# First feed-forward's down part in groups of three, four and four pairs of chunks, with the products and vector work at the seam reordered

**Profile.** The page is one execution under the profiler, slowest core; times in us unless marked ns, Lnnn a source line. Parts: engine busy times, 40 slices in busy tenths (PEclk is TensorE's granted clock), DMA queues, the critical chain, the costliest instruction groups (busy, mean ns, idle before and its releaser), DMA issues.

```text
span 1249.5 us, 14380 instructions; the slowest of 8 cores (1238.6 to 1249.5 us)
## 1 busy us (share of the span) xinstructions
PE 1201.2 (96%) x5597; PEld 995.3 (80%) x5597; DVE 802.6 (64%) x886; ACT 502.0 (40%) x631; POOL 387.4 (31%) x236
## 2 busy tenths in 40 slices
PE   7999999999999969999999999899999999999996
PEld 5878888888888758888888888888877887878875
DVE  4766565556555468877777388751255565799877
ACT  4533333333334244343325326210143444657654
POOL 4545545546546233535211700101223213000000
PEclk9999999999999979999999999999999999999998
DMA  8655434545343599687742012105244564799993
GB/s 273 200 160 194 156 139 144 173 164 191 131 152 108 182 270 272 185 225 192 197 111 70 19 52 84 35 1 168 84 137 155 185 183 132 239 301 346 335 317 133
DMA packets 61011, 212.26 MB, mean 170 GB/s; under 512 B 7300, under 2 KB 7684, under 8 KB 50960
## 3 DMA queue, kind: packets, MB, share of 16 engines
q1 hardware_dynamic: 59632, 206.53, 52.9%
q10 hardware_dynamic: 1312, 4.81, 1.2%
HBM read 179.02 MB, written 32.24 MB: 169 GB/s over the span
## 4 chain that ended last, share of the span: by engine, by line
PE 82%; DVE 7%; DMA 6%; ACT 2%; POOL 2%; issue 1%; SPq 0%; DVEq 0%
PE banks L1074 10%; PE banks L1075 10%; PE banks L1076 10%; PE banks L408 8%; PE banks L410 7%; PE banks L409 7%; PE banks L741 6%; PE banks L743 6%; PE banks L744 6%; DMA mixer<-in_w_own 5%; PE banks L1650 2%; DVE x_transposed L376 2%; POOL segments L229 2%; PE banks L402 1%; PE banks L1658 1%
## 5 line engine op out<-in xcount | busy, mean ns | idle before, releaser
L229 POOL TENSOR_TENSOR segments<-raw,segments 128x1024 fp32r<-128x1024 f32 x25 | 69.6, 2796 | 226.7 <-ACT segments L224 193.6
L787 POOL TENSOR_TENSOR segments<-sums,segments 128x512 fp32r<-128x512 f32 x60 | 88.0, 1478 | 145.3 <-ACT segments L780 145.3
L1074 PE MATMUL banks<-x_transposed,segments 128*128 128x512 f32 x320 | 124.5, 389 | 0.0
L1075 PE MATMUL banks<-x_transposed,segments 128*128 128x512 f32 x320 | 124.5, 389 | 0.0
L1076 PE MATMUL banks<-x_transposed,segments 128*128 128x512 f32 x320 | 124.5, 389 | 0.0
L224 ACT CAST segments<-raw 128x1024 fp32r<-128x1024 f32 x56 | 58.3, 1048 | 130.5 <-DMA raw<-in_w_split 82.2
L408 PE MATMUL banks<-x_transposed,segments 128*128 128x512 f32 (+1 forms) x256 | 99.2, 387 | 10.8 <-DVE x_transposed L846 9.2
L1074 PE MATMUL banks<-mixer_parts,segments 128*128 128x512 f32 x240 | 95.3, 397 | 11.5 <-ACT mixer L935 7.9
L754 DVE SCALAR_TENSOR_TENSOR x_and_later<-banks,x_and_later 128x512 f32<-128x512 f32 x112 | 76.0, 686 | 47.0 <-PE banks L744 46.8
L409 PE MATMUL banks<-x_transposed,segments 128*128 128x512 f32 (+1 forms) x256 | 97.3, 380 | 0.0
L410 PE MATMUL banks<-x_transposed,segments 128*128 128x512 f32 (+1 forms) x256 | 97.3, 380 | 0.0
(11 more groups left out here) (274 smaller groups left out, 2861.7 us busy)
## 6 DMA issues: line engine op xcount, KB each, us to landing
mixer<-in_w_own SPq DMA_DIRECT2D x36, 1024.0 KB, 17.1
raw<-in_w_split SPq DMA_DIRECT2D x57, 512.0 KB, 3.9
mixer<-in_w_ffn SPq DMA_DIRECT2D x42, 512.0 KB, 6.2
own_weights<-in_w_own SPq DMA_DIRECT2D x12, 1024.0 KB, 17.0
h_sums<-mixer SPq DMA_DIRECT2D x11, 1024.0 KB, 4.2
d_sums<-mixer SPq DMA_DIRECT2D x11, 1024.0 KB, 5.4
raw<-in_w_ffn SPq DMA_DIRECT2D x20, 512.0 KB, 4.2
own_weights<-h_sums SPq DMA_DIRECT2D x39, 256.0 KB, 4.8
```

What stands on the lines that cost most here:

```text
L229: nc.gpsimd.tensor_tensor(lo, raw[n % 2], hi, ALU.subtract).then_inc(w_split, 1)
L787: nc.gpsimd.tensor_tensor(lo, src, hi, ALU.subtract).then_inc(sem("f_split"), 1)
L1074: nc.tensor.matmul(bank, wh[:, c], BH[j][:, k, :], start=first, stop=False, skip_group_check=True)
L1075: nc.tensor.matmul(bank, wh[:, c], BL[j][:, k, :], start=False, stop=False, skip_group_check=True)
```

**Old kernel.**

| | before |
|---|---|
| time, median of 3 (lowest to highest) | 1253.06 us (1250.78 to 1253.72) |
| the profiled execution's own time | 1251.24 us |
| its span, slowest of 8 cores | 1249.5 us (cores 1238.6 to 1249.5) |
| TensorE matmul busy | 1201.2 us, 96% of the span |
| VectorE busy | 802.6 us, 64% |
| ScalarE busy | 502.0 us, 40% |
| GpSimd busy | 387.4 us, 31% |
| chain that ended last | PE 82%, DVE 7%, DMA 6% |

**Computes.**

```python
D_MODEL, SEQ, FFN_HIDDEN = 1024, 1024, 2816

def swiglu(x, wg, wu, wd):
    return (jax.nn.silu(x @ wg) * (x @ wu)) @ wd

x = layer_norm(DEEPNORM_ALPHA * x + 0.5 * swiglu(x, ffn_wg[0], ffn_wu[0], ffn_wd[0]), ln_g[0], ln_b[0])
mix = token_mix(x, ...)
#   in token_mix: qk_a = silu(causal_conv(qk_a, conv_w, conv_b)), then mlstm_chunkwise(q_a, k_a, ...)
```

**Patch.** It does these things:

- The 11 pairs form three groups (3, 4, 4) instead of four (2, 3, 3, 3), so there are 21 steps with 84 `down_evac` instead of 28 with 112. The 77 units and their matmuls stay.
- Units 0 to 3 are loaded before the store of the last pair's weight sums; the store of the last hidden sums comes behind unit 31 instead of unit 13.
- TensorE does the first half of the first down step before the last `S4` product and the second half after it.
- ScalarE casts unit 2 alone before its last copy, and in every pair copies before it applies the SiLU of quadrant 0.
- VectorE's last hidden products and sums are dealt out among the `down_evac` of the first steps; the hidden sums of pair 0 come later; among the first 14 units every odd one from 3 on is split by GpSimd.
- In the mLSTM's preparation the last half convolution of the keys comes before the first two `p_vector` instead of after them.

```diff
--- before.py
+++ after.py
@@ -570,16 +570,16 @@
                     load_raw(sp, 2 * i + 3, 0)
                     load_raw(sp, 2 * i + 3, 1)
                 load_down(sp, i)
+            for n in range(4):
+                load_unit(sp, n)
             store_down(sp, FI - 1)
-            for n in range(14):
+            for n in range(4, 32):
                 load_unit(sp, n)
             store_hidden(sp, FI - 1, 0)
             store_hidden(sp, FI - 1, 1)
-            for n in range(14, 24):
-                load_unit(sp, n)
             load(sp, B_V0)
             load(sp, B_V0 + 1)
-            for n in range(24, 48):
+            for n in range(32, 48):
                 load_unit(sp, n)
             load(sp, B_V0 + 2)
             load(sp, B_V0 + 3)
@@ -589,11 +589,9 @@
 
 
         T1, T2, T3, T4 = range(7, 11)
-        HD_ORDER = [(0, j) for j in (S1, S3, S2, S4)]
+        HD_ORDER = []
         for _i in range(1, FI):
-            if _i > 1:
-                HD_ORDER += [(_i - 1, j) for j in (S1, S3, S2, S4)]
-            HD_ORDER += [(_i - 1, j) for j in (T1, T3, T2, T4)]
+            HD_ORDER += [(_i - 1, j) for j in (S1, S3, S2, S4, T1, T3, T2, T4)]
         HD_ORDER += [(FI - 1, j) for j in (T1, T3, T2, T4, S1, S3, S2, S4)]
         HD_AT = {product: n for n, product in enumerate(HD_ORDER)}
 
@@ -634,12 +632,12 @@
 
 
 
-        GROUPS = [range(0, 2), range(2, 5), range(5, 8), range(8, 11)]
+        GROUPS = [range(0, 3), range(3, 7), range(7, 11)]
         STEPS = [(A11, A11), (S2, T2), (S3, T3), (A22, T4), (S1, T1), (A12, A12), (S4, A22)]
         UNITS = [(g, j, i) for g, pairs in enumerate(GROUPS) for j in range(7) for i in pairs]
         N_UNITS = len(UNITS)
         UNIT_AT = {unit: n for n, unit in enumerate(UNITS)}
-        UNIT_POOL = [n for n in range(N_UNITS) if n % 3 == 2]
+        UNIT_POOL = [n for n in range(N_UNITS) if (n % 2 == 1 and n > 1 if n < 14 else n % 3 == 2)]
         H_AT = {A22: 0, A12: 1, S3: 2, A11: 3, S1: 4, S2: 5, S4: 6}
         D_AT_SUM = {T4: 0, T2: 1, T1: 2, T3: 3}
         SLOTS = [(RING, XR, 2048 * k) for k in range(7)] + [(G2, G2R, 2048 * k) for k in range(6)]
@@ -696,6 +694,10 @@
             if n in UNIT_POOL:
                 return sem("dn_lo_pool"), UNIT_POOL.index(n) + 1
             return sem("dn_lo"), n + 1 - sum(m < n for m in UNIT_POOL)
+
+        def step_lo(k):
+
+            return [n for n, (g, j, _) in enumerate(UNITS) if 7 * g + j == k and n not in UNIT_POOL]
 
         def unit_lo(dve, n):
             hi, lo, plain = unit_slot(n)
@@ -920,7 +922,6 @@
             b_lo(dve, A22, 1)
             b_lo(dve, S3, 0)
             b_lo(dve, S3, 1)
-            hidden_sum(dve, 0, S1, S3, S2, S4)
 
         def copy(act, s, m):
 
@@ -990,10 +991,10 @@
                 a_lo(pool, u, S4)
                 if i < FI - 1:
                     a_lo(pool, g, S1, S2, A22, S3)
-            unit_lo_pool(pool, range(27))
+            unit_lo_pool(pool, range(35))
             lo_mix(pool, B_V0)
             lo_mix(pool, B_V0 + 1)
-            unit_lo_pool(pool, range(27, 51))
+            unit_lo_pool(pool, range(35, 51))
             lo_mix(pool, B_V0 + 2)
             lo_mix(pool, B_V0 + 3)
             unit_lo_pool(pool, range(51, N_UNITS))
@@ -1005,8 +1006,8 @@
                 copy(act, 2 * i, 0)
                 a_hi(act, u, A12)
                 a_hi(act, 2 * i, S4)
+                copy(act, 2 * i, 1)
                 silu(act, i, 0)
-                copy(act, 2 * i, 1)
                 a_hi(act, u, S1, S2, A22, S3)
                 copy(act, 2 * i, 2)
                 if i < FI - 1:
@@ -1024,12 +1025,12 @@
                 if i < FI - 1:
                     a_hi(act, g, S1, S2, A22, S3)
                 else:
-                    unit_hi(act, range(2, 4))
+                    unit_hi(act, range(2, 3))
                 copy(act, u, 2)
-            unit_hi(act, range(4, 24))
+            unit_hi(act, range(3, 32))
             hi_mix(act, B_V0)
             hi_mix(act, B_V0 + 1)
-            unit_hi(act, range(24, 48))
+            unit_hi(act, range(32, 48))
             hi_mix(act, B_V0 + 2)
             hi_mix(act, B_V0 + 3)
             unit_hi(act, range(48, N_UNITS))
@@ -1109,9 +1110,11 @@
                 product(u, A11, A12)
                 product(g, S4)
                 product(u, S1, S2, A22, S3)
+            down_tensor(pe, 0, 0, [0, 1])
             product(N_SETS - 1, S4)
+            down_tensor(pe, 0, 0, [2, 3])
             for g in range(len(GROUPS) - 1):
-                for j in range(7):
+                for j in range(1 if g == 0 else 0, 7):
                     down_tensor(pe, g, j)
             for j in range(6):
                 down_tensor(pe, LAST, j)
@@ -1146,6 +1149,8 @@
                 if i > 1:
                     last_part(i - 1)
                 sum_1_2_4(dve, u)
+                if i == 1:
+                    hidden_sum(dve, 0, S1, S3, S2, S4)
                 down_sums(dve, i - 1)
                 sum_3(dve, u)
                 combine(dve, 2 * i, 1)
@@ -1157,23 +1162,29 @@
                     sum_1_2_4(dve, g)
                     sum_3(dve, g)
             down_sums(dve, FI - 1)
-            for n in range(2):
+            for n in step_lo(0) + step_lo(1):
                 unit_lo(dve, n)
-            first_parts(FI - 1)
-            unit_lo(dve, 3)
-            last_part(FI - 1)
+            i = FI - 1
+            combine(dve, 2 * i + 1, 1)
+            combine(dve, 2 * i + 1, 2)
+            beside = {1: [lambda: combine(dve, 2 * i + 1, 3)], 2: [lambda: hidden(dve, i, 1)], 3: [lambda: hidden(dve, i, 2)],
+                      4: [lambda: hidden_sum(dve, i, S1)], 5: [lambda: hidden_sum(dve, i, S3)],
+                      6: [lambda: hidden_sum(dve, i, S2)],
+                      7: [lambda: hidden(dve, i, 3), lambda: hidden_sum(dve, i, S4)]}
 
             for g in range(len(GROUPS)):
                 for j in range(7):
                     k = 7 * g + j + 2
-                    ahead = [n for n, (a, b, _) in enumerate(UNITS) if 7 * a + b == k and n not in UNIT_POOL]
+                    ahead = step_lo(k)
                     if g == LAST and j >= 4:
                         break
+                    for task in beside.get(k - 2, []):
+                        task()
                     for q in range(4):
                         for n in ahead[q:q + 1]:
                             unit_lo(dve, n)
                         down_evac(dve, g, j, q)
-            for n in (N_UNITS - 2, N_UNITS - 1):
+            for n in step_lo(7 * LAST + 6):
                 unit_lo(dve, n)
             for q in range(4):
                 down_evac(dve, LAST, 4, q)
@@ -2584,7 +2595,8 @@
             qa_vector(dve, range(2, H_A))
             xs_lo(dve, 0)
             xs_lo(dve, 1)
-            keys(3, first_p)
+            keys(3)
+            first_p()
             for h in range(2, H_A):
                 p_vector(dve, h)
             for h in range(H_A):
```

**Outcome.** New time over old: 0.9866, so faster.

The changed kernel takes 1236.93 us (median; 1234.56 to 1251.14), the kernel before 1253.39 us in the same comparison (1250.78 to 1253.96). The ratio is 0.9866, with a 95% interval of 0.9841 to 0.9892: 16.8 us less, between 13.5 and 19.9 us. The ratio leaves disturbed executions out, so it does not rest on the 1251.14.

A forecast was written before the change was run, and what follows sets the result against it. Outside the seam TensorE was taken to bound the down part, with the time to gain in the seam. 1253 - 15 (seam) - 2.5 (key convolution) = 1235.5, plus 1.5 for late loads: 1237 us, between 1229 and 1247.

The forecast's parts named there:

- main term: At the seam, 430 to 470 us: TensorE lost 19.2 us to pauses and slow clock; earlier loads gain 15 us.
- the loads would be issued about 9 us sooner: At the seam: loads issue when the last set's A11 product is done, about 9 us sooner, so the 7.9 us pause goes.
- The forecast of 15 us for the seam: At the seam: with shorter waits and a steadier clock TensorE loses 4 us in place of 19, a gain of 15.
- The wait before the last S4: At the seam: about 1 us of TensorE waiting expected to remain before the last S4.
- the 3 us for units that arrive late: At the seam: some 3 us of TensorE waiting expected while the next units arrive.
- The second wait at the seam: TensorE's 4.6 us wait for the first eviction, behind VectorE's hidden products and sums, was to go too.
- Regrouping: In the down part, bounded by TensorE: removing 28 evictions from VectorE's list brings almost nothing by itself.
- The key convolution: Earlier key convolution releases the SiLU for which TensorE waited 3.4 us; counted as a gain of 2.5 us.
- The 1.5 us added for loads that come late: Added 1.5 us for late loads, since the DMA engines were already 0.96 busy at the seam.
- The strongest way to end slower: Units can't arrive sooner: TensorE waits 4.6 us in each of the first five steps, 1258 us; chance of slower 0.03.

**Why the prediction was right, and what it missed.**

The kernel went from 1253.4 to 1236.9 us (ratio 0.9866, 0.9841 to 0.9892), where 1237 was forecast. The main term was right in mechanism and nearly in size; smaller ones were off and cancelled, so that the number was hit to a tenth of a microsecond is luck. In the profiled executions the mean of the cores' spans fell by 19.3 us, 3.3 more than the 16 that the forecast sums to, and the slowest core's by 16.7.

- **The main cause: late loads at the seam held ScalarE, and through it TensorE.** In the kernel before, the loads of the first down units were issued only after a store that waits for VectorE's sums (the store at 429.83 us, the first load at 430.26); the casts of these units stood ahead of a copy in ScalarE's list, and TensorE needed the copy. It stood still for 7.9 us (5.0 to 7.9 over the cores) and then ran its next matmuls at the lower clock level, with a mean granted clock of 0.79 in the 40 us from 430 us on. With only these loads moved ahead of the store the old kernel became 12.4 us faster (ratio 0.9901, 0.9874 to 0.9928), of 16.8 us for the whole change. With only this undone in the changed kernel, TensorE waited 6.7 us for the same copy again and 8.0 us were given back (ratio 0.9930, 0.9904 to 0.9956); there the wait for the first eviction did not come back with it. That the loads would be issued about 9 us sooner in the work's order was right: 9.4 us on core 4.
- **The forecast of 15 us for the seam came true as 14.7 us**, in the stretch from the last S2 product to the last down matmul, mean of the cores (239.1 to 224.4 us). The forecast was 4 us lost in place of 19. Against 221.1 us, what that stretch took on cores where TensorE waited for nothing, 3.3 us were lost in the mean in place of 18.0. Its numbers were read on core 4, though, and there the gain was 17.6 us (240.8 to 223.2): the 15 was 2.6 us too small for that core. The wait before the last S4, forecast as 1 us, was 1.8 us on every core, and it was not new: it had been 1.6 to 1.8 us before. Of the 3 us for units that arrive late nothing came in the first down steps.
- **The second wait at the seam**, 4.6 us for the first eviction behind VectorE's hidden products, was put down to that work standing in one piece. That is part of it. With the loads alone moved, and the piece left as it was, it fell to 2.2 us on the same core (from 3.3 to 6.4 over all cores to 2.1 to 4.9), as all of the piece began earlier. With the piece put into the changed kernel, it came back as 7.0 to 11.6 us and cost 10.4 us in all, but there TensorE does half a down step before S4, and the piece's first task waits for S4, so the run overstates it.
- **Regrouping was forecast to bring almost nothing, and did not help.** From 470 to 650 us TensorE ran 799 matmuls instead of 796 on core 4, with 28 evictions fewer: VectorE was off its path. With the old groups of two, three, three and three pairs in the new seam the kernel took 1.8 us less (ratio 0.9852, interval 0.9826 to 0.9878), not to be told from the change, and the stretch of the seam and down part was 2.3 us shorter, without the 1.8 us wait on any core. The first step of three pairs makes the second step need a fifth unit, which is loaded behind the store and whose low part stands ahead of the combination that S4 needs: that is the 1.8 us wait.
- **The key convolution was undersized.** The 3.4 us wait was counted as 2.5 us. The score matmuls went from 11.6 to 7.0 us, so 4.6 us, more than the wait itself. With the old order back they took 10.7 to 11.6 us and the kernel 3.8 us more (ratio 0.9896, 0.9874 to 0.9919; the interval overlaps that of the change, and the time alone would not show it).
- **The step that was missed: pair 0's hidden sums.** The prediction gave no term to their move. They now come later on VectorE, their store is issued later (71.74 us for its first part), and ScalarE's next copies wait for it to land. TensorE's pause there went from 2.1 us to between 2.9 and 5.6 us by core, with a granted clock of 0.66 in the 10 us behind it on some. The stretch of gate and up products grew by 2.0 us in the mean and 4.6 us on the worst core. With the sums back in their old place the pause is 2.1 us again and the stretch is as short as before. The whole kernel was no faster for that (1238.5 us, ratio 0.9881, 0.9841 to 0.9921), so what the step costs end to end is not shown.
- **The 1.5 us added for loads that come late** had little to answer to them: TensorE's waits for evictions, 525 to 532 us into the changed kernel, are 0.3 us in the mean of the cores and 1.4 us on core 3, the slowest. By luck the term is near the size of the missed step.
- **The strongest way to end slower**, that the units can't arrive sooner and each early step waits, did not happen: DMA engines were 0.96 busy in 430 to 470 us before and 0.92 after, but moved 280 instead of 263 GB/s, and in the changed kernel's profiled execution TensorE waited for no eviction on any core before 525 us, some 80 us into the down part, and for 0.75 us at once at most from then on.

**What to carry to other kernels.**

At a seam between two stages, find what stands at the head of each engine's list, and follow the longest wait of the bottleneck engine back through the lists to the first thing issued late: here one store ahead of four loads in the DMA queue cost 12 us on TensorE, which itself waited only for a ScalarE copy behind the casts of what was loaded. Size such a term by counting the instructions of the bottleneck engine in the stretch against what a full stretch runs; that holds the pauses and the slow clock together. And when a piece of work is moved later on an engine that is not the bottleneck, look at what its result is stored to and who waits for that store to land.

**What the runs showed of the hardware.**

- After the 7.9 us pause TensorE's matmuls started 0.43 us apart, 1.9 times the 0.226 us of a full stretch: that is the lower of the two clock levels, 1.2 instead of 2.4 GHz. After the 1.8 us pause of the changed kernel the granted clock stayed 1.00 on core 4; on core 3 about eight matmuls from 446.95 us on started 0.43 us apart, and the mean of 440 to 450 us was 0.85. So a pause's price isn't its length alone: taking the long one (5.0 to 7.9 us by core) out of the old kernel, with the slow clock and the part of the next wait that hung on it, brought 12.4 us.
- A subtraction of 128x1024 elements on VectorE took 1.22 us alone, and up to 3.42 us beside GpSimd's subtractions in the changed kernel on core 3 (VectorE, then GpSimd):

```profile
465.79 3.42 DVE L705 TENSOR_TENSOR mixer_parts<-mixer,mixer_parts 128x1024 fp32r<-128x1024 f32 x1
```

```profile
465.27 2.84 POOL L712 TENSOR_TENSOR mixer_parts<-mixer,mixer_parts 128x1024 fp32r<-128x1024 f32 x1
```

  The VectorE operation ends at 469.21, 1.1 us behind the end of GpSimd's at 468.11, which is about its own length of 1.22 us, as if it had begun its work only then. Others on this core kept to 1.22 us though they overlapped with GpSimd's, so not every pair collides. The Trainium skill, in "SBUF — State Buffer", section "Who interferes with whom", says that such an operation of VectorE with both inputs in SBUF contends with GpSimd's reads; the trace agrees, with 1.22 against 3.42 us. At most places VectorE had the time for it. On core 3 it had not: between 525 and 532 us TensorE waited three times for evictions (0.75, 0.32 and 0.32 us). Ahead of each stood such a stretched subtraction, the first of which began late, after 7.02 us of waiting for a cast (TensorE's wait, VectorE, GpSimd):

```profile
PE banks L743 <- DVE x_and_later L756: 1.4, 3, 0.7
```

```profile
521.77 3.22 DVE L705 TENSOR_TENSOR x_transposed<-own_weights,x_transposed 128x1024 fp32r<-128x1024 f32 x1 [7.02 <-ACT x_transposed L690]
524.92 0.68 DVE L756 SCALAR_TENSOR_TENSOR x_and_later<-banks,x_and_later 128x512 f32<-128x512 f32 x1
525.52 2.80 DVE L705 TENSOR_TENSOR x_transposed<-own_weights,x_transposed 128x1024 fp32r<-128x1024 f32 x1
```

```profile
521.50 5.74 POOL L229 TENSOR_TENSOR segments<-raw,segments 128x1024 fp32r<-128x1024 f32 x2
```

  How much of the 1.4 us is the late cast and how much the collision was not tried.
